# Opening of a decoder layer: fewer weights fetched beside the first columns, loads six blocks ahead

## The edit

The first block of columns takes only two chunks of w_in product by product as x arrives (2 MB instead of 4 MB beside x), and no unread products stand between them. The next two chunks are loaded whole, when the seventh of the eight pieces of x's first block has landed, and are multiplied whole after the sum of squares. The second block of x waits for the third chunk, and the third block of x (94 columns) is issued after the second piece of the second block; its products come after row 11 of the second block instead of row 7. ScalarE and VectorE take their work in the matching order. Ring loads of w_in and w_out wait for the block six places ahead of them in the order of use, not nine, though the slot is free earlier; w_up and w_down keep nine.

```diff
-JOIN, SUM0, SUM2 = 5, 1, 7
+SUM2 = 11
...
+        WQ = [RING[0].rearrange("p (n c e) -> p n c e", n=2, c=8)]
+        WQ += [RING[1][:, 1024 * h:1024 * h + 1024].rearrange("p (n c e) -> p n c e", n=2, c=4) for h in range(2)]
+        WFIRST = [(0, c) if c < 8 else (c // 4 - 1, c % 4) for c in range(16)]
...
             for i in range(8):
                 eng.dma_start(out=XS0[:, 2 * i:2 * i + 2, :], in_=xs0_d[i].rearrange("p (c t) -> p c t", c=2)).then_inc(s_x0[i], 16)
-                if i == 3:
-                    eng.dma_start(out=XS2, in_=xs2_d.rearrange("p (c t) -> p c t", c=16)).then_inc(s_x2, 16)
-                    eng.wait_ge(s_wq[0], 16)
-
-            eng.wait_ge(s_wq[2], 16)
+
+            eng.wait_ge(s_w[2], 16)
             for i in range(8):
                 eng.dma_start(out=XS1[:, 2 * i:2 * i + 2, :], in_=xs1_d[i].rearrange("p (c t) -> p c t", c=2)).then_inc(s_x1[i], 16)
+                if i == 1:
+                    eng.dma_start(out=XS2, in_=xs2_d.rearrange("p (c t) -> p c t", c=16)).then_inc(s_x2, 16)
...
                 if b >= NR:
-                    eng.wait_ge(s_unit, LAST[b - NR])
+
+                    eng.wait_ge(s_unit, LAST[b - (6 if b < BLK_UP else NR)])
                 eng.dma_start(out=RING[b % NR], in_=src).then_inc(s_w[b % NR], 16)
...
-            for q in range(4):
-                eng.dma_start(out=WQ[:, :, q, :], in_=wq_d[q].rearrange("p (n e) -> p n e", n=4)).then_inc(s_wq[q], 16)
+            for q in range(3):
+                dst = RING[0] if q < 1 else RING[1][:, 1024 * (q - 1):1024 * q]
+                src = wq_d[0] if q < 1 else wq_d[1, :, 1024 * (q - 1):1024 * q]
+                eng.dma_start(out=dst, in_=src).then_inc(s_wq[q], 16)
...
+            eng.wait_ge(s_x0[6], 16)
+            load_w(2)
+            load_w(3)
             eng.wait_ge(s_x1[2], 16)
             load_w(4)
...
                 scaled(0, c)
-                for n, (kind, j) in enumerate(FIRST):
+                for n, (kind, j) in enumerate(FIRST[:2]):
                     b = begin((kind, j, 0))
-                    ins = eng.matmul(bank(b), W16[n][:, c, :], HT[:, c, 0:512], start=(c == 0), stop=(c == 15))
+                    ins = eng.matmul(bank(b), first_weights(n, c), HT[:, c, 0:512], start=(c == 0), stop=(c == 15))
                     if c == 15:
                         ins.then_inc(s_unit, 1)
-
-                for k in range(2 if c < 14 else 0):
-                    eng.matmul(bank(BANK[("ss", 0, 0)]), W16[k][:, c, :], HT[:, c, 0:512], start=True, stop=True)
+            sum_pairs(0)
+            for n in range(2, 4):
+                proj((*FIRST[n], 0), weights(n), 0)
 
             for c in range(16):
                 scaled(1, c)
                 for n, (kind, j) in enumerate(FIRST):
-                    if n == 3 and c < JOIN:
-                        continue
...
-                if c == SUM0:
-                    sum_pairs(0)
                 if c == SUM2:
                     b = begin(("ss", 0, 2))
                     eng.wait_ge(s_acc, ACN[2])
                     eng.matmul(bank(b, 94), onesf, ACC2, start=True, stop=True).then_inc(s_unit, 1)
...
@@ vector_program
             for p in range(8):
                 prepare(0, p)
-                if p == 4:
-                    prepare_last()
+            gate(0, 0)
+            gate(1, 0)
             for p in range(8):
                 prepare(1, p)
-                if p == 1:
-                    gate(0, 0)
-                    gate(1, 0)
+                if p < 2:
+                    scale_a(p, 0)
...
```

More of the change, by code:

```diff
@@ L74, in build @@
     xr_d = dr("xr", [4, 128, 4 * NTOK])
-    wq_d = dr("w_first", [4, 128, D])
-    win_d = dr("w_in", [20, 128, D])
+    wq_d = dr("w_first", [2, 128, D])
+    win_d = dr("w_in", [22, 128, D])
     wout_d = dr("w_out", [16, 128, D])
@@ L143, in build, with first_weights @@
         RING = [view(o_ring + s * 4096, BF16, D) for s in range(NR)]
-        WQ = view(o_ring, BF16, 4 * D).rearrange("p (n q e) -> p n q e", n=4, q=4)
+        WQ = [RING[0].rearrange("p (n c e) -> p n c e", n=2, c=8)]
+        WQ += [RING[1][:, 1024 * h:1024 * h + 1024].rearrange("p (n c e) -> p n c e", n=2, c=4) for h in range(2)]
+        WFIRST = [(0, c) if c < 8 else (c // 4 - 1, c % 4) for c in range(16)]
+        def first_weights(n, c):
+            part, k = WFIRST[c]
+            return WQ[part][:, n, k, :] if n < 2 else W16[n][:, c, :]
         W16 = [r.rearrange("p (c e) -> p c e", c=16) for r in RING]
@@ L212, in build @@
         for n, (kind, j) in enumerate(FIRST):
+            if n == 2:
+                unit(("ss", 0, 0), "act", 7)
             unit((kind, j, 0), "dve", n)
-        unit(("ss", 0, 0), "act", 7)
         unit(("ss", 0, 2), "act", 2)
@@ L271, in build @@
         LAST = [max(done((kind, j, tb)) for tb in range(3)) for kind, j in CHUNKS]
+        LAST[0:2] = [max(LAST[0:2])] * 2
         LAST += [done(("wo", d, 2)) for d in range(16)]
@@ L280, in build @@
         HTD, SQN, ACN = {}, {}, {}
[L281 to L286, removed]
+        for p in range(8):
+            HTD[(0, p)], SQN[(0, p)], ACN[(0, p)] = p + 1, p + 1, p
+            HTD[(1, p)] = p + 9 + (p >= 3)
+            SQN[(1, p)] = p + 9 + (p >= 4)
+            ACN[(1, p)] = p + 7 + 4 * (p >= 4)
+        HTD[2], SQN[2], ACN[2] = 12, 13, 14
         GI = {jt: n + 1 for n, jt in enumerate(GATE_ORDER)}
@@ L299, in build @@
         s_wl = [sem("w_late_in%d" % i) for i in range(NLATE)]
-        s_wq = [sem("w_first_in%d" % i) for i in range(4)]
+        s_wq = [sem("w_first_in%d" % i) for i in range(3)]
         s_x0 = [sem("x0_in%d" % i) for i in range(8)]
@@ L401, in load_w @@
                 if b < BLK_WO:
-                    src = win_d[b - 4]
+                    src = win_d[b - 2]
                 elif b < BLK_UP:
@@ L470, in weights @@
             def weights(b):
-                eng.wait_ge(s_w[b % NR], 16 * (b // NR + (b % NR >= 4)))
+                eng.wait_ge(s_w[b % NR], 16 * (b // NR + (b % NR >= 2)))
                 return b % NR
@@ L502, in tensor_program @@
             for c in range(16):
-                if c % 4 == 0:
-                    eng.wait_ge(s_wq[c // 4], 16)
+                if WFIRST[c][1] == 0:
+                    eng.wait_ge(s_wq[WFIRST[c][0]], 16)
                 scaled(0, c)
-                for n, (kind, j) in enumerate(FIRST):
+                for n, (kind, j) in enumerate(FIRST[:2]):
                     b = begin((kind, j, 0))
-                    ins = eng.matmul(bank(b), W16[n][:, c, :], HT[:, c, 0:512], start=(c == 0), stop=(c == 15))
+                    ins = eng.matmul(bank(b), first_weights(n, c), HT[:, c, 0:512], start=(c == 0), stop=(c == 15))
                     if c == 15:
                         ins.then_inc(s_unit, 1)
-                for k in range(2 if c < 14 else 0):
-                    eng.matmul(bank(BANK[("ss", 0, 0)]), W16[k][:, c, :], HT[:, c, 0:512], start=True, stop=True)
+            sum_pairs(0)
+            for n in range(2, 4):
+                proj((*FIRST[n], 0), weights(n), 0)
             for c in range(16):
@@ L517, in tensor_program @@
                 for n, (kind, j) in enumerate(FIRST):
-                    if n == 3 and c < JOIN:
-                        continue
-                    b = begin((kind, j, 1)) if c == (JOIN if n == 3 else 0) else BANK[(kind, j, 1)]
-                    for k in range(JOIN + 1) if n == 3 and c == JOIN else (c,):
-                        ins = eng.matmul(bank(b), W16[n][:, k, :], HT[:, k, 512:1024], start=(k == 0), stop=(k == 15))
+                    b = begin((kind, j, 1)) if c == 0 else BANK[(kind, j, 1)]
+                    ins = eng.matmul(bank(b), first_weights(n, c), HT[:, c, 512:1024], start=(c == 0), stop=(c == 15))
                     if c == 15:
                         ins.then_inc(s_unit, 1)
-                if c == SUM0:
-                    sum_pairs(0)
                 if c == SUM2:
@@ L530, in tensor_program @@
                     eng.matmul(bank(b, 94), onesf, ACC2, start=True, stop=True).then_inc(s_unit, 1)
+                    eng.wait_ge(s_htd, HTD[2])
                     b = begin("four")
@@ L533, in tensor_program @@
                         for k in range(16):
-                            ins = eng.matmul(bank(b)[:, 94 * n:94 * n + 94], W16[n][:, k, :], HT[:, k, 1024:NCOL], start=(k == 0),
+                            ins = eng.matmul(bank(b)[:, 94 * n:94 * n + 94], first_weights(n, k), HT[:, k, 1024:NCOL], start=(k == 0),
                                              stop=(k == 15))
@@ L775, in scalar_program @@
                 prepare(0, p)
-                if p == 4:
+            rsqrt_row(0, 0)
+            for p in range(8):
+                prepare(1, p)
+                if p == 3:
                     eng.wait_ge(s_x2, 16)
                     eng.activation(out=SQ2.rearrange("p (c t) -> p c t", c=16), in_=XS2, func=AF.Square).then_inc(s_sq, 1)
-            for p in range(8):
```

(29 more changed lines are left out.)

## The computation

```python
# per core: 30 columns of history before, 1024 prompt columns, 64 sample columns
h = rmsnorm(x, norm_mix_g)
proj = h @ w_in                        # a | gate | xb, 8 chunks of 128 rows each
u = a * sigmoid(gate)
c = silu(head_layernorm(depthwise_causal_conv([conv_hist, u]), ln_g, ln_b))
p = multiscale_pool(pool_hist, xb)     # windows 2, 4, 8, 16, then a 256 x 256 product
x = x + concat(c, p) @ w_out
m = relu(rmsnorm(x, norm_ffn_g) @ w_up)
x = x + (m * m) @ w_down
y = rmsnorm(x, final_norm_g)
```

## Baseline

| | before |
|---|---|
| time, three runs (us) | 1357.14, 1482.81, 1601.82 |
| profiled execution's own time (us) | 1355.4 |
| span of its slowest core (us) | 1354.4 |
| TensorE busy in the span | 1315.5 us (97%) |
| VectorE, ScalarE, GpSimd busy | 33%, 23%, 8% |
| chain that ended last: TensorE, DMA, all else | 94%, 3%, 3% |

### Profiler output for the unedited kernel

One profiled execution on the slowest core, in us unless ns is written; L12 is line 12 of the kernel. 1 busy time (PEld: TensorE's weight loads), 2 busy tenths in 40 slices (PEclk: granted clock), 3 DMA queues, 4 the chain that ended last, 5 costly groups with the idle time before them and its releaser, 6 DMA issues.

```text
span 1354.4 us, 23375 instructions; the slowest of 8 cores (1350.2 to 1354.4 us)
## 1 busy us (share of the span) xinstructions
PE 1315.5 (97%) x9250; PEld 664.8 (49%) x9250; DVE 446.5 (33%) x795; ACT 316.4 (23%) x581; POOL 113.7 (8%) x205
## 2 busy tenths in 40 slices
PE   4999999799999999999999999999999999999997
PEld 1455454344444444444444444444444444445566
DVE  3696555544332221222212122121221212222366
ACT  3636475443341120000211000011100001111123
POOL 1111122000000000000000000000000000001000
PEclk9999999899999999999999999999999999999999
DMA  9997574777458434444343444434444344447024
GB/s 222 215 176 153 105 121 100 163 222 174 71 102 134 75 66 79 66 75 72 69 78 65 76 71 70 78 65 77 69 72 78 64 77 69 73 77 127 1 106 160
DMA packets 43755, 135.96 MB, mean 100 GB/s; under 512 B 4688, under 2 KB 13008, under 8 KB 43216
## 3 DMA queue, kind: packets, MB, share of 16 engines
q0 software_dynamic: 27024, 89.73, 40.9%
q1 hardware_dynamic: 16624, 44.73, 11.1%
HBM read 201.37 MB, written 12.11 MB: 158 GB/s over the span
## 4 chain that ended last, share of the span: by engine, by line
PE 94%; DMA 3%; DVE 1%; issue 1%; ACT 1%; SPq 0%; DVEq 0%; ACTq 0%; POOLq 0%
PE psum L642 35%; PE psum L652 26%; PE psum L479 10%; PE psum L593 9%; PE psum L665 8%; PE psum L562 2%; DMA arena<-arena 1%; DMA arena<-w_first 1%; PE psum L508 1%; PE psum L522 1%; PE psum L513 0%; PE psum L586 0%; DVE arena L1179 0%; PE psum L541 0%; PE psum L569 0%
## 5 line engine op out<-in xcount | busy, mean ns | idle before, releaser
L642 PE MATMUL psum<-arena 128*128 128x512 bf16 (+1 forms) x3072 | 472.9, 317 | 0.0
L652 PE MATMUL psum<-arena 128*128 128x512 bf16 (+1 forms) x2304 | 354.4, 317 | 0.0
L642 PEld LDWEIGHTS psum<-arena 128*128 128x128 bf16 x3072 | 230.4, 98 | 242.1 <-issue 1.1
L652 PEld LDWEIGHTS psum<-arena 128*128 128x128 bf16 x2304 | 172.9, 98 | 181.3
L873 ACT ACTIVATE arena<-arena 128x512 bf16<-128x512 f32 (+1 forms) x192 | 90.1, 500 | 733.4 <-DVE arena L1162 733.4
L1162 DVE SCALAR_TENSOR_TENSOR arena<-psum,arena 128x512 f32<-128x512 f32 (+1 forms) x192 | 97.1, 532 | 375.0 <-PE psum L642 369.7
L1135 DVE TENSOR_TENSOR arena<-psum,arena 128x512 f32<-128x512 f32 (+1 forms) x192 | 98.0, 533 | 340.4 <-PE psum L652 280.7
L479 PE MATMUL psum<-arena 128*128 128x512 bf16 (+1 forms) x944 | 152.4, 322 | 0.0
L665 PE MATMUL psum<-arena 128*128 128x128 bf16 (+2 forms) x1024 | 119.3, 279 | 1.0 <-ACT arena L873 1.0
L593 PE MATMUL psum<-arena 128*128 128x512 bf16 (+1 forms) x768 | 118.3, 317 | 0.3 <-DVE arena L1020 0.3
L479 PEld LDWEIGHTS psum<-arena 128*128 128x128 bf16 x944 | 75.6, 98 | 75.8 <-issue 2.2
(11 more groups left out here) (91 smaller groups left out, 515.8 us busy)
## 6 DMA issues: line engine op xcount, KB each, us to landing
arena<-w_up POOLq DMA_DIRECT2D x64, 512.0 KB, 5.2
arena<-w_down POOLq DMA_DIRECT2D x64, 512.0 KB, 5.1
arena<-arena SPq DMA_DIRECT2D x32, 400.0 KB, 7.4
arena<-w_in POOLq DMA_DIRECT2D x20, 512.0 KB, 10.6
arena<-xs SPq DMA_DIRECT2D x16, 512.0 KB, 10.8
arena<-w_out POOLq DMA_DIRECT2D x16, 512.0 KB, 16.2
arena<-xr SPq DMA_DIRECT2D x3, 2176.0 KB, 26.7
y<-arena SPq DMA_DIRECT2D x8, 640.0 KB, 3.2
```

The source lines that it names most:

```text
L642: ins = eng.matmul(bank(b, n), W16[slot][:, c, :], H2T[:, c, c0:c0 + n], start=(c == 0), stop=(c == 15))
L652: ins = eng.matmul(bank(b, n), W16[slot][:, f, :], AT[:, f, c0:c0 + n], start=(f == 0), stop=(f == 15))
```

## Forecast, written ahead of the run

TensorE, busy 97% of the span, was taken as the bound, so only the opening (4 us) and the last convolution (9 us) could give time: 1357 - 13 = 1344 us, range 1334 to 1359.

## On the chip

The kernel needs nearly the same time, 0.2% less.

The changed kernel takes 1354.3 us (median of 19 runs, lowest 1352.6) against 1358.0 us (19 runs, lowest 1356.0). Some executions of both kernels ran with a whole die at a lower clock and are left out of every ratio; without them the medians are 1354.2 and 1357.2 us, and the ratio after to before is 0.998, 95% interval 0.9973 to 0.9987. So the change is real, and small: about 3 us.

A forecast was written before the change was run, and what follows sets the result against it.

The forecast's parts named there:

- 9 of at most 10.6 us: Last convolution: idle 6.6, slow convolution 2.2 and slow 48 products 1.8 us could go; 9 us was counted.
- the 1.8 us for the 48 slow products: After the last convolution: 48 products take 9.42 us against 7.66, counted as time that could go with the idle.
- The opening: 4 us forecast: Opening, up to x7: bound by the arrival of x, x7 starts at 55 to 56 us instead of 60.06.
- I expect it again near 52 us: Opening: the last piece of x, landed by 51.75 us before, was expected to land near 52 us again.
- the 28 unread products: Opening: products whose results are not read, part of TensorE's backlog before x7, about 6.2 us.
- the strongest way to a slower time: Second block: TensorE's lower clock doubles 64 products' 14 us, copies stay late: about 1371 us; only the opening suffers: 1362.
- the slow convolution: Last convolution, after the idle: 6.17 us against 3.99, counted as 2.2 us that could go.

## Afterwards

### Why the prediction was wrong

The forecast was 1344 us, 13 us faster; the change gave about 3.

**The main cause: the copies of u for the last convolution still fell into ring loads, and the slowest core still waited for them.** I had said that six places ahead spreads the burst of loads and that 9 of at most 10.6 us go. The burst was named rightly, its size was not. Seven loads (six together, the seventh 4 us after the first) became four (three together, and again one 4 us after the first). The three that go out together do so because GpSimd's program is in order: it had stood 28.98 us before the last gate's sigmoid, so the blocks that those three loads wait for were long done, nine or six places ahead, and the wait that was changed does not hold them; it holds only the loads after them. They went out 4.4 us ahead of the copies, which then took 14.9 us (14.7 before). On the slowest core TensorE's idle fell only from 6.63 to 4.36 us, and the slow products after it stayed. With six places ahead alone, and the opening as before, the ratio was 0.9975 (0.9964 to 0.9986): the whole gain of the change. The number that shows the cause: with the kernel before and one wait added, which holds these loads until the copies have landed, the copies take 6.5 to 7.5 us, no core waits, and the time is 0.9932 of before (1347.4 and 1348.7 us), about 9 us, which is the size that I had counted for the whole wait. One term of the 10.6 us was misread: the 1.8 us for the 48 slow products are not the wait's. Seven of the eight cores of the kernel before waited 5.0 to 6.3 us and took 7.74 us for them, full speed; in the changed kernel with the same wait added, one core that did not wait at all took 9.42.

**The forecast came true on half of the cores, and the slowest is measured.** Cores go in pairs of neighbours (0 and 1, 2 and 3, ...). Where four loads are in flight, the core of a pair that is ahead, the leading one, has its copies in 11.2 to 11.4 us and stops for at most 0.46 us; the one behind, the trailing one, needs 14.1 to 14.9. The forecast did not foresee that the two cores of a pair would part: 1344 us is about what the leading cores show (median span 1343.0 us over 16 runs); the trailing ones, at 1351.8, set the time. In the 8 us after the issue of its copies each core of the pair 6 and 7 has its DMA engines busy throughout (1.05 and 1.02), but the leading core, 6, moved 227 GB/s and the trailing one, 7, 175. The Trainium skill's page HBM Reference, under Specifications (TRN2), says that the two cores of a pair share the bandwidth of one memory; this trace fits that, but no run here stopped one core's loads alone, so whether the partner's loads slow the copies, and how the two cores divide the bandwidth, is not shown.

**The opening: 4 us forecast, none on the core that counts.** The step that failed was "the bytes that must land before the last piece of x are the same, so I expect it again near 52 us". This counts bytes and takes the transfers as never pausing. The bytes are the same, but the queue is not kept full: with two loads waiting for the seventh piece of x, and x's second block waiting for one of those loads, DMA was only 17 to 72% busy from 24 to 28 us. The last piece landed at 53 to 57 us, and x7 (the first products after x's second block), forecast at 55 to 56 us, began at 61.44 us on the slowest core against 60.06 before. The new opening alone, with loads nine ahead, gave a ratio of 0.9993 (0.9983 to 1.0004). That the dry stretch holds it was shown in the changed kernel with the ring loads held for the copies: asking for the two chunks when the fifth piece has landed fills it to 95% and more, and x7 begins 2.9 us earlier on average, at 54.4 to 58.8 us. The ratio to the kernel before, 0.9929 with the loads held alone, becomes 0.991, about 2.6 us less, though the intervals (0.9912 to 0.9947 and 0.9892 to 0.9928) overlap. With both faults mended the gain is about 12 us, close to the 13 forecast: what the two stretches hold was sized about rightly, but the change did not free it.

**What was right.** With a smaller first load TensorE starts at about 12 instead of 18 us, and without the 28 unread products it mostly waits for x, as was said; only from 54.25 us does core 7 work on to x7 without a stop. What each of the two gave was not separated. The fall of the clock without them, named as the strongest way to a slower time, did come in places: core 7 was granted 0.68 of the clock from 44 to 48 us, core 1 0.70 from 48 to 52. It did not hold the opening there: core 7 still waited 0.78 us for the next scaled rows of x before 54.25 us. And the slow convolution is the wait's own cost. Core 7, in stretches of 1 us, after its idle began at 247.9 us:

```profile
249.00:250.00 1.00, 0.00 (x0) 0.00 (x0) 0.00 (x0) 0.00 (x0) 0.00 (x0) 1.00 1.01 307
250.00:251.00 1.00, 0.00 (x0) 0.00 (x0) 0.00 (x0) 0.00 (x0) 0.00 (x0) 0.64 1.05 385
251.00:252.00 1.00, 0.00 (x0) 0.00 (x0) 0.00 (x0) 0.00 (x0) 0.00 (x0) 0.50 1.27 280
...
256.00:257.00 1.00, 1.00 (x16) 0.43 (x12) 0.21 (x1) 1.00 (x2) 0.00 (x0) 0.50 0.00 0
257.00:258.00 1.00, 1.00 (x24) 0.57 (x20) 0.00 (x0) 0.85 (x2) 0.00 (x0) 0.95 0.00 0
```

The clock falls to 0.50, the 1.2 GHz level, while TensorE stands, and is back only at about 257 us, when more than half of the convolution (from 252.29 us) is done: 6.33 us instead of 3.99.

### What to carry to other kernels

A prefetch distance bounds how far loads run ahead, not when they go out: where the issuing engine is held by something else, the loads that have become due leave in one burst, and a short transfer that TensorE waits for should be protected by name, by making the bulk loads wait for it (here one wait, 9 us). Where loads are chained, each asked for when the one before has landed, look at the busy share of DMA in exactly that stretch: here it was 17 to 72% for 4 us, and asking earlier brought the end of the opening forward by 2.9 us. And read all cores before summing gains: a gain that only the leading core of each pair gets does not show in the slowest.

### What the runs showed of the hardware

- Copies from on-chip to on-chip memory are slowed by loads from HBM that another engine issued: four copies of 400 KB each took 6.2 to 7.5 us with the loads held and 11.2 to 15.8 us beside four to seven loads of 1 MB. The Trainium skill's page DMA: Bandwidth & Descriptors, under "Issuing engines are not separate DMA queues", says that transfers run on the same 16 DMA engines and interleave whoever issues them; the trace agrees.
- The two cores of a pair part and stay apart. With four loads in flight, a lead of 1.8 to 4.5 us in the copies' issue gave the leading core 11.2 to 11.5 us for them and its neighbour 14.1 to 14.9; issued together, both took over 14 us. With seven loads (the new opening alone) leads of 3.2 to 4.3 us helped little: 13.2 to 13.9 us against 14.2 to 14.5. The lead is there before any of this: in the changed kernel the leading cores begin x7 2.9 to 4.5 us ahead of their neighbours and issue the copies 2.9 to 4.5 us ahead. Why one core of a pair comes through the opening earlier stays open.
- The low clock after short gaps did not come every time. With gaps of at most 0.4 us around the products of the last layer norm, 48 products took 7.74 us on core 4 of the changed kernel with the loads held, and 9.42 us on core 2 when the third and fourth chunk were also asked for earlier, where the granted clock was 0.54 to 0.61 from 254 to 258 us without any wait at the convolution. So the 1.8 us that the forecast put down to the copies are not theirs; what brings them on one core and not on another stays open.
